# A decoder layer on eight cores: squares moved from GpSimd to ScalarE, key loads moved from SyncE's queue to GpSimd's, weight copies moved one slot later

## Chip, cores and metric

One Trainium2 chip, one program on all 8 NeuronCores, each with its own share of the sequence and no exchange between them. The time is the device time in microseconds of the slowest core. Each core has TensorE (PE, matrix products), VectorE (DVE), ScalarE (ACT, activation functions), GpSimd (POOL) and SyncE (SP, which here only issues DMAs); each executes its own list of instructions in order and waits at semaphores. DMAs are issued by SP, ACT and POOL, each from its place in its list.

## What is computed

One layer over x of 16384 rows and 1024 columns. The change touches the sums of squares of the first norm, the projections, the dilated attention and the first slots of the forgetting attention:

```
h = rmsnorm(x, g_mix_pre)
fq, fk, fv, fgate, dq, dk, dv = split(h @ w_in)
o_fox = forgetting_attention(fq, fk, fv, cumsum(log_sigmoid(fgate + b_f)))   # causal, 8 heads of 64
o_dil = dilated_attention(dq, dk, dv, rel_bias)                              # windows 128/512/2048, dilations 1/4/16, 8 heads
x = x + rmsnorm(concat(o_fox, o_dil) @ w_out, g_mix_post)
x = x + rmsnorm(memory_cross_attention(rmsnorm(x), rmsnorm(mem)), ...)
x = x + rmsnorm((silu(h @ w_gate) * (h @ w_up)) @ w_down, ...)
```

## The kernel before

Each core owns 2048 of the rows, as two chunks (X = 0 and 1), and goes through four stages. Every engine has one function per stage (`sp_own`, `pe_own`, `act_own`, ... for the first, `_dil`, `_fox` and `_tail` for the others), and the order in which these functions issue instructions is the order on the engine: nothing is scheduled by a tool.

**Projection (`*_own`).** Twelve blocks of 512 columns of the transposed x, `load_x(b)`, each 2 MB: blocks 0 to 7 give keys and values of the dilated attention (pieces `DK` and `DV`, four each), blocks 8 to 11, the core's own rows, 16 pieces more (`DQ`, `K`, `V`, `Q`) and the gates `F`. A piece is eight matrix products (L501, L498) into one of four PSUM banks; ACT evicts it (L545 to L559) and issues its store to DRAM from its own queue (a `DV` store: L550). For the norm, a block's x is squared into the single tile XSQ (POOL, L655), PE sums the squares with eight products (L466), ACT makes `RSTD` of the sum (Ln, Exp), and DVE multiplies x by it into `HT` (`normed`, L589), which the pieces read. PE's list for block b is: sum of squares of block b + 1, then the pieces of block b. XT, the tile of x, has two buffers, so `load_x(b)` waits for `normed(b - 2)`. The six slabs of w_in (`load_w`, 2 MB each) come in between on SP's queue, and DVE and ACT scale them by the norm's gain into WQD and WKV; `WSTAGE`, their two staging tiles, lie in DQ and QAB. From block 7 on SP also loads 16 tiles `XNE` of rows of x for the third stage, four between two loads of x; each but the first two waits until DVE has squared the tile two before it (`square_early`, L602), and DVE comes to these in its loop over blocks, after `ones_of`, which waits for the stores of `DV` of an earlier block.

**Dilated attention (`*_dil`).** Eight pairs of heads (chunk X, pair p), 11 units of scores each; PE writes the scores of unit n + 2 (L755) and then weighs the values of unit n. The keys of a pair, `load_keys(k)` into DKR (768 KB, two buffers), wait until the scores of pair k - 2 have been issued (s_ds); the values of two pairs, `load_values`, seven DMAs into VB (two buffers), wait until the products with the values of two pairs before are done (s_dp). All stand in one list on SP.

**Forgetting attention (`*_fox`).** 15 slots s of 1024 foreign keys, then the core's own. A slot has four groups g of 16 units; among its units PE projects the keys and values of the next slot (`group_pieces`), one PSUM bank for all of these, and DVE copies each piece out (`piece_out`, L1326, L1333) before PE may write the next. Between pieces DVE also forms `QSEL` (`choose`) and squares the tiles XN of a later slot (`square`, L1263), which SP loads two ahead. POOL issues the load of the slot's x, `load_xb(s + 2)` (L1465, 4 MB of float32 cast to 2 MB of bf16), and behind it six DRAM to DRAM copies of weights (`CASTS`, L1506) that cast them to bf16 for the last stage.

## Time and profile before

| | |
|---|---|
| time, median of 3 runs | 2712.61 us (2708.25 to 2802.55) |
| time of the profiled execution | 2711.86 us |
| its span on the slowest core (core 4) | 2710.2 us |
| PE busy | 2444.8 us, 90% of the span |
| ACT, DVE, POOL busy | 1664.3, 1088.7, 292.5 us |
| projection, last product (L487) | 377.89 us |
| dilated attention, first scores (L755) | 382.68 us |
| forgetting attention, first product (L1137) | 572.53 us |
| last stage, first product with w_out (L1684) | 2040.33 us |

All times in the text are microseconds from the start of the span of core 4 in this one execution. "L501" is line 501 of the kernel before. A share of busy time is an average over four stages that have different limits; a wait is read in its own stage.

### The profile page before, as it was taken

The numbers are of one execution on the slowest core, as the hardware profiler recorded it, in microseconds if no ns is written. First come the engines' busy times: TensorE is split into PE (matmuls) and PEld (weight loads), VectorE is DVE, ScalarE is ACT, GpSimd is POOL, SyncE is SP. The second block draws the span as 40 slices with busy tenths as digits, with TensorE's granted clock in tenths as the row PEclk, the third lists the DMA queues.
The fourth block names the chain that finished last, engine by engine and source line by source line (L and its number), as shares of the span: only waits on it lengthen the run. The fifth ranks groups of instructions, "written<-read, shape, count | busy, mean of one in ns | idle before, by whom it ended". The sixth has DMA issues, their size and how long they took to land.

```text
span 2710.2 us, 46390 instructions; the slowest of 8 cores (2686.5 to 2710.2 us)
## 1 busy us (share of the span) xinstructions
PE 2444.8 (90%) x16094; PEld 967.0 (36%) x16094; DVE 1088.7 (40%) x1533; ACT 1664.3 (61%) x2032; POOL 292.5 (11%) x328
## 2 busy tenths in 40 slices
PE   3979987787999999999999999998886799999997
PEld 1334445542233333333333333322332344444443
DVE  3564026662455555544333333222213443433421
ACT  2323346645788888888888888899773352424311
POOL 3332000030001111011110000000001201011011
PEclk8989987798999999999999999999996899999999
DMA  7964444437356543565534653113002136344454
GB/s 222 290 228 167 128 128 125 113 67 105 72 102 117 102 83 69 100 117 102 96 71 84 118 106 78 40 38 103 3 1 101 55 110 186 100 140 152 136 183 128
DMA packets 201599, 302.65 MB, mean 112 GB/s; under 512 B 58272, under 2 KB 109216, under 8 KB 201248
## 3 DMA queue, kind: packets, MB, share of 16 engines
q1 hardware_dynamic: 112944, 218.02, 25.9%
q0 software_dynamic: 70000, 61.74, 16.3%
q10 hardware_dynamic: 18432, 19.93, 2.1%
q8 instruction: 139, 2.28, 0.3%
q14 instruction: 84, 0.69, 0.1%
HBM read 324.68 MB, written 49.81 MB: 138 GB/s over the span
## 4 chain that ended last, share of the span: by engine, by line
PE 74%; DMA 8%; ACT 6%; issue 5%; DVE 4%; POOL 1%; SPq 1%; ACTq 0%; DVEq 0%; POOLq 0%
PE psall L1059 10%; PE psall L1099 9%; PE psall L1739 9%; PE psall L1036 8%; PE psall L1040 8%; PE psall L1110 6%; PE psall L1632 5%; PE psall L501 4%; DMA XN<-xns 3%; PE psall L498 2%; PE psall L1684 2%; PE psall L781 2%; DMA DQ<-w_a 2%; PE psall L755 1%; ACT P L1230 1%
## 5 line engine op out<-in xcount | busy, mean ns | idle before, releaser
L1230 ACT ACTIVATE P<-psall,RS 128x1024 bf16<-128x1024 f32 x960 | 1060.8, 1114 | 185.9 <-PE psall L1059 149.6
L1739 PE MATMUL psall<-HTf,WC 128*128 128x512 bf16 x1408 | 319.7, 383 | 1.5 <-ACT HTf L1809 1.3
L1099 PE MATMUL psall<-P,VW 128*64 128x512 bf16 x1920 | 299.2, 392 | 0.0
L1036 PE MATMUL psall<-XB,WKV 128*128 128x512 bf16 x960 | 252.5, 388 | 28.2 <-DVE VW L1333 16.8
L1040 PE MATMUL psall<-WKV,XB 128*128 128x512 bf16 x960 | 248.7, 384 | 7.3 <-DVE KT L1326 5.6
L1059 PE MATMUL psall<-QAB,KT 64*128 64x512 bf16 x1024 | 199.7, 386 | 11.5 <-ACT P L1230 11.5
L1333 DVE TENSOR_TENSOR VW<-psall,VS 128x512 bf16<-128x512 f32 x120 | 83.0, 691 | 301.4 <-PE psall L1040 301.4
L1739 PEld LDWEIGHTS psall<-HTf,WC 128*128 128x128 bf16 x1408 | 136.7, 99 | 168.7 <-issue 13.5
L1110 PE MATMUL psall<-P,WREP 128*32 128x512 bf16 x1920 | 192.0, 390 | 0.0
L1059 PE MATMUL psall<-QSEL,KT 64*128 64x512 bf16 x896 | 175.8, 389 | 1.9 <-ACT P L1230 1.8
L1326 DVE CAST KT<-psall 128x512 bf16<-128x512 f32 x120 | 82.9, 691 | 190.7 <-PE psall L1036 190.7
L1632 PE MATMUL psall<-WC,AT 128*128 128x512 bf16 x704 | 153.5, 379 | 2.7 <-DVE AT L1941 2.7
L1263 DVE SCALAR_TENSOR_TENSOR XN<-XN 128x1024 f32<-128x1024 f32 x104 | 126.7, 1218 | 67.5 <-DMA XN<-xns 67.5
L501 PE MATMUL psall<-HT,WQD 128*128 128x512 bf16 x640 | 143.3, 382 | 0.0
L1465 POOL DMA_DIRECT2D XB<-xTs x15 | 13.7, 912 | 1182.4 <-PE psall L1036 919.0
L846 DVE TENSOR_TENSOR PD<-ES,EB 128x1024 bf16<-128x1024 f32 x88 | 104.3, 1223 | 60.9 <-ACT ES L833 59.3
L1036 PEld LDWEIGHTS psall<-XB,WKV 128*128 128x128 bf16 x960 | 76.6, 99 | 143.9 <-issue 87.0
L1110 PEld LDWEIGHTS psall<-P,WREP 128*32 128x32 bf16 x1920 | 49.3, 93 | 198.1 <-issue 198.1
L1040 PEld LDWEIGHTS psall<-WKV,XB 128*128 128x128 bf16 x960 | 75.6, 98 | 119.4 <-issue 60.3
L833 ACT ACTIVATE ES<-psall 128x1024 f32<-128x1024 f32 x88 | 88.2, 1021 | 43.4 <-PE psall L755 39.8
L1059 PEld LDWEIGHTS psall<-QAB,KT 64*128 64x128 bf16 x1024 | 50.0, 92 | 170.8 <-issue 170.4
L1099 PEld LDWEIGHTS psall<-P,VW 128*64 128x64 bf16 x1920 | 67.6, 108 | 109.2 <-issue 109.2
(197 smaller groups left out, 2836.2 us busy)
## 6 DMA issues: line engine op xcount, KB each, us to landing
XN<-xns SPq DMA_DIRECT2D x104, 512.0 KB, 4.7
XB<-xTs POOLq DMA_DIRECT2D x15, 2048.0 KB, 21.6
XT<-xT SPq DMA_DIRECT2D x12, 2048.0 KB, 14.0
WC<-Wg_b SPq DMA_DIRECT2D x88, 256.0 KB, 2.6
WC<-Wu_b SPq DMA_DIRECT2D x88, 256.0 KB, 2.7
WC<-Wd_b SPq DMA_DIRECT2D x88, 256.0 KB, 2.7
DV_s<-ESV ACTq DMA_DIRECT2D x48, 192.0 KB, 5.8
XNE<-xns SPq DMA_DIRECT2D x16, 512.0 KB, 6.8
```

The source lines that it names most:

```text
L501: ins = e.matmul(PR_ps[k % 4], W[:, kc, col0:col0 + 128], H[:, kc, :], start=(kc == 0), stop=(kc == 7))
L833: e.activation(out=ES[n % 4], in_=PSALL[:, 1024 * (n % 2):1024 * (n % 2) + 1024], func=AF.Exp).then_inc(s_de, 1)
L846: e.tensor_tensor(out=PD[n % 6].rearrange("p (h b c) -> p h b c", h=2, c=w), in0=ES[n % 4].rearrange("p (h b c) -> p h b c", h=2, c=w), in ...
L1036: ins = e.matmul(ps, WKV[:, kc, 128 * p:128 * (p + 1)], X_[:, kc, 512 * half:512 * half + 512], start=(kc == 0), stop=(kc == 7))
L1040: ins = e.matmul(ps, X_[:, kc, 128 * kt:128 * (kt + 1)], WKV[:, kc, 512:1024], start=(kc == 0), stop=(kc == 7))
L1059: ins = e.matmul(S2[h], KT[r, p, 128 * kt:128 * (kt + 1)], Q[r, :], start=True, stop=True)
L1099: e.matmul(O_ps[half][64 * h:64 * h + 64, c0:512], V[:, 128 * p + 64 * h:128 * p + 64 * h + 64], PR[n % NRING][:, 512 * h + c0:512 * h + 5 ...
L1110: ins = e.matmul(DEN_ps[row:row + 32, c0:512], lhs, PR[n % NRING][:, 512 * h + c0:512 * h + 512], start=(kt == 0), stop=(kt == 7), skip_gr ...
L1230: e.activation(out=PR[n % NRING], in_=S2, func=AF.Exp, scale=RS[s % 2][:, kt:kt + 1]).then_inc(s_exp, 1)
L1263: e.scalar_tensor_tensor(out=XN[q % 2], in0=XN[q % 2], scalar=1.0, in1=XN[q % 2], op0=ALU.mult, op1=ALU.mult, accum_out=SS[s % 2][:, j:j + ...
L1632: ins = e.matmul(PSB[4 * hh + t], ATt[:, 2 * jp + a, 128 * t:128 * (t + 1)], WC[c % NWC][:, 512 * a:512 * (a + 1)], start=(jp == 0 and a = ...
L1739: ins = e.matmul(ps, WC[c % NWC][:, 128 * kc:128 * (kc + 1)], HT3[tb % 2][:, kc, :], start=(kc == 0), stop=(kc == 7))
```

## The change

Four things, with their lines in the diff.

1. The squares of the projection's x are an activation on ACT instead of a product on POOL. Block 0's stands first in ACT's list, block 1's after the first `RSTD`, and that of block b + 2 in block b, ahead of its fifth piece. The first two slabs of weights are scaled apart from each other, and PE's waits for them move from ahead of block 0 to its first `DK` and its first `DV` piece.
2. XT gets a third buffer (block to buffer: `XSLOT`), SP's first loads stand in another order (constants behind the first three x), and the scaling of the later slabs on DVE comes a block later.
3. The keys of pairs 2 to 7 are loaded from POOL's queue, the values stay on SP's. SP also no longer waits for the end of the stage before it loads the first XN.
4. In the third stage, DVE's `choose(0, 1)` to `choose(0, 3)` move from before slot 0 into its first group, and the copies of weights begin in slot 1.

```diff
-        XT = [v3(tile_in(pa, f"XT{i}", 8 * 512), 512) for i in range(2)]
+        XT01 = [v3(tile_in(pa, f"XT{i}", 8 * 512), 512) for i in range(2)]
...
+        XT = XT01 + [v3(tile_in(pe1, "XT2", 8 * 512), 512)]
...
+        XSLOT = (0, 1, 2, 0, 1, 2, 0, 1, 2, 0, 1, 0)
...
             def load_x(b):
-                if b >= 2:
-                    e.wait_ge(s_ht, b - 1)
+                if x_prev[b] is not None:
+                    e.wait_ge(s_ht, x_prev[b] + 1)
...
             load_w(0)
+            load_w(1)
+            load_x(1)
+            load_x(2)
             e.dma_start(out=SCAL, in_=scal_d).then_inc(d_const, 16)
...
-            e.wait_ge(d_gpre, 16)
-            for i in range(2):
+            def squares(b):
+                e.wait_ge(d_x[XSLOT[b]], 16 * x_nth[b])
+                if b >= 1:
+                    e.wait_ge(s_ss, b)
+                e.activation(out=XSQ, in_=XT[XSLOT[b]], func=AF.Square).then_inc(s_xsq, 1)
...
+            squares(0)
+            e.wait_ge(d_gpre, 16)
+            scaled_odd(0)
             rstd(0)
+            squares(1)
+            scaled_odd(1)
...
-                for kind, i, col0 in block_pieces(b):
+                for np_, (kind, i, col0) in enumerate(block_pieces(b)):
+                    if np_ == 4 and b + 2 < 12:
+                        squares(b + 2)
...
-                if b < 4:
-                    scaled(2 + b, range(8))
-                if b == 4:
+                if 1 <= b < 5:
+                    scaled(1 + b, range(8))
+                if b == 5:
...
-            for b in range(12):
-                e.wait_ge(d_x[b % 2], 16 * (b // 2 + 1))
-                if b >= 1:
-                    e.wait_ge(s_ss, b)
-                e.tensor_tensor(out=XSQ, in0=XT[b % 2], in1=XT[b % 2], op=ALU.mult).then_inc(s_xsq, 1)
...
-            load_values(e, 1)
-            for k in range(2, 8):
-                load_keys(e, k)
-                if k % 2 == 0 and k // 2 + 1 < 4:
-                    load_values(e, k // 2 + 1)
+            for k2 in range(1, 4):
+                load_values(e, k2)
...
         def pool_dil(e):
             projected(e)
+            for k in range(2, 8):
+                load_keys(e, k)
...
         def sp_fox(e):
-            diled(e)
...
-            for p in range(1, 4):
-                choose(0, p)
...
+                        if s == 0 and g == 0 and k >= 1:
+                            choose(0, k)
...
-                for src, dst in CASTS[per_slot * s:per_slot * (s + 1)]:
-                    e.dma_start(out=dst, in_=src).then_inc(d_wb, 16)
+                if s >= 1:
+                    for src, dst in CASTS[per_slot * (s - 1):per_slot * s]:
+                        e.dma_start(out=dst, in_=src).then_inc(d_wb, 16)
```

Where the instructions stand. First, ACT in the projection, block 8, from the eviction of the fourth `DK` piece to that of the second `DV` piece (EST and ESV are the eviction tiles, s_pr is PE's signal that a piece is in PSUM, d_x1 the landing of block 10's x). Before:

```order
L559 ACTIVATE EST<-psall 128x512 [waits s_pr,d_est3]
L567 DMA DK_s<-EST 128x512 [waits s_prfree]
L545 ACTIVATE ESV<-psall 128x4x64 [waits s_pr,s_esv,d_esv0]
L547 ACTIVATE ESV<-psall 128x4x64
L550 DMA DV_s<-ESV 128x768 [waits s_prfree]
```

Now:

```order
L580 ACTIVATE EST<-psall 128x512 [waits s_pr,d_est3]
L588 DMA DK_s<-EST 128x512 [waits s_prfree]
L529 ACTIVATE XSQ<-XT 128x4096 [waits d_x1,s_ss]
L566 ACTIVATE ESV<-psall 128x4x64 [waits s_pr,s_esv,d_esv0]
L568 ACTIVATE ESV<-psall 128x4x64
L571 DMA DV_s<-ESV 128x768 [waits s_prfree]
```

The square, with its wait for x, now stands between two evictions of one block; before, that wait was on POOL, ahead of nothing but the next square.

Second, the loads of the dilated attention on SP's queue, from the keys of pair 2 to those of pairs 3 and 4 (DKR keys, VB values). Before:

```order
L709 DMA DKR<-DK_s 128x3072 [waits s_ds]
L719 DMA VB<-DV_s 128x4x384 [waits s_dp]
L719 DMA VB<-DV_s 128x4x384 x2
L722 DMA VB<-DV_s 64x8x384 x2
L723 DMA VB<-DV_s 128x16x384
L725 DMA VB<-DV_s 128x9x384
L709 DMA DKR<-DK_s 128x3072 [waits s_ds] x2
```

Now, on POOL's queue:

```order
L726 DMA DKR<-DK_s 128x3072 [waits s_ds] x5
L1480 DMA XB<-xTs 128x8x1024 [waits s_dp]
L1480 DMA XB<-xTs 128x8x1024
```

The keys have nothing between them any more; behind them stand the first two loads of x of the third stage.

Third, POOL's list in slots 0 and 1 of the forgetting attention (XB the slot's x, WREP a copy of the value weights, the rest the copies of weights). Before:

```order
L1465 DMA XB<-xTs 128x8x1024 [waits s_ctp,s_pj]
L1474 CAST WREP<-WS 128x2048 [waits s_ga]
L1506 DMA Wout_b<-w_out 64x16384
L1506 DMA Wxq_b<-w_xq 16x16384
L1506 DMA Wxk_b<-w_xk 16x16384
L1506 DMA Wxv_b<-w_xv 16x16384
L1506 DMA Wxo_b<-w_xo 16x16384
L1506 DMA Wg_b<-w_gate 1024x1x128
L1465 DMA XB<-xTs 128x8x1024 [waits s_pj]
L1474 CAST WREP<-WS 128x2048 [waits s_ga,s_pv]
L1506 DMA Wu_b<-w_up 1024x1x128
```

Now:

```order
L1480 DMA XB<-xTs 128x8x1024 [waits s_ctp,s_pj]
L1489 CAST WREP<-WS 128x2048 [waits s_ga]
L1480 DMA XB<-xTs 128x8x1024 [waits s_pj]
L1489 CAST WREP<-WS 128x2048 [waits s_ga,s_pv]
L1522 DMA Wout_b<-w_out 64x16384
L1522 DMA Wxq_b<-w_xq 16x16384
L1522 DMA Wxk_b<-w_xk 16x16384
L1522 DMA Wxv_b<-w_xv 16x16384
L1522 DMA Wxo_b<-w_xo 16x16384
L1522 DMA Wg_b<-w_gate 1024x1x128
```

The first six copies, five of them in rows of 16384 elements, stand behind the x and WREP of slot 1 instead of those of slot 0, in the same order.

## Rows read from the trace of the kernel before

**Rows 1.** Waits of TensorE, 0 to 380 us: total us, times, longest us.

```profile
PE psall L466 <- POOL XSQ L655: 67.7, 9, 22.2
```

**Rows 2.** The one line of GpSimd's squares: min/median/max ns, first and last start.

```profile
L655 POOL TENSOR_TENSOR XSQ<-XT x12: 7002/7014/8457, 15.1 to 263.6; 128x4096 bf16<-128x4096 f32 x12
```

**Rows 3.** Timeline, first two blocks: start us, us, engine, line, what [idle before <-releaser].

```profile
36.75 7.17 POOL L655 TENSOR_TENSOR XSQ<-XT 128x4096 bf16<-128x4096 f32 x1 [14.66 <-DMA XT<-xT]
...
47.54 7.88 PE L501 MATMUL psall<-HT,WQD 128*128 128x512 bf16 x32
```

**Rows 4.** Timeline, blocks 6 to 9.

```profile
176.36 7.01 POOL L655 TENSOR_TENSOR XSQ<-XT 128x4096 bf16<-128x4096 f32 x1 [25.28 <-DMA XT<-xT]
177.74 6.72 DVE L602 SCALAR_TENSOR_TENSOR XNE<-XNE 128x1024 f32<-128x1024 f32 x1 [4.71 <-DMA XNE<-xns]
183.62 3.57 PE L466 MATMUL psall<-XSQ,ONESB 128*128 128x512 bf16 x8 [12.45 <-POOL XSQ L655]
...
186.99 8.12 PE L501 MATMUL psall<-HT,WQD 128*128 128x512 bf16 x32
...
197.29 7.01 POOL L655 TENSOR_TENSOR XSQ<-XT 128x4096 bf16<-128x4096 f32 x1 [13.92 <-DMA XT<-xT]
...
206.28 7.07 PE L501 MATMUL psall<-HT,WQD 128*128 128x512 bf16 x32
...
248.52 1.89 PE L466 MATMUL psall<-XSQ,ONESB 128*128 128x512 bf16 x8
...
250.25 7.07 PE L501 MATMUL psall<-HT,WQD 128*128 128x512 bf16 x32
...
263.63 7.01 POOL L655 TENSOR_TENSOR XSQ<-XT 128x4096 bf16<-128x4096 f32 x1 [34.55 <-DMA XT<-xT]
```

**Rows 5.** Chain that ended last, 125 to 210 us: start us, us, what.

```profile
156.57 1.85 DMA DV_s<-ESV
```

**Rows 6.** Windows: stretch, length, busy us of each engine, PEclk, DMA share, GB/s.

```profile
76.00:130.00 54.00, 47.24 (x211) 20.61 (x210) 24.34 (x54) 18.09 (x40) 21.25 (x4) 0.97 0.93 302
```

**Rows 7.** Timeline of ScalarE, start of the last stage.

```profile
2040.17 1.06 ACT L1787 ACTIVATE SQJ<-MEMX 128x1024 bf16<-128x1024 f32 x1 [1.07 <-DVE QAB L1399]
```

**Rows 8.** Waits of TensorE, 378 to 570 us.

```profile
PE psall L755 <- DMA DKR<-DK_s: 21.1, 2, 10.7
```

**Rows 9.** Timeline of TensorE, one marker instruction per pair of heads.

```profile
425.60 1.25 PE L755 MATMUL psall<-DQ,DKR 64*64 64x64 bf16 x32
...
457.08 1.24 PE L755 MATMUL psall<-DQ,DKR 64*64 64x64 bf16 x32
...
476.87 1.25 PE L755 MATMUL psall<-DQ,DKR 64*64 64x64 bf16 x32
```

**Rows 10.** Timeline of the SP queue, same stretch.

```profile
443.03 4.53 SPq L709 DMA_DIRECT2D DKR<-DK_s  x2
```

**Rows 11.** Tile DKR, all its loads.

```profile
DMA to landing us min/median/max: 4.1/8.5/11.4
```

**Rows 12.** Tile XB, the two loads issued inside 520 to 590 us.

```profile
DMA to landing us min/median/max: 18.4/23.3/28.1
```

**Rows 13.** Timeline of TensorE, start of the third stage.

```profile
609.86 1.02 PE L1040 MATMUL psall<-WKV,XB 128*128 128x512 bf16 x4 [1.70 <-DVE VW L1333]
```

**Rows 14.** Timeline of VectorE, slots 0 and 1.

```profile
662.65 1.22 DVE L1263 SCALAR_TENSOR_TENSOR XN<-XN 128x1024 f32<-128x1024 f32 x1 [21.07 <-DMA XN<-xns]
...
756.08 1.23 DVE L1263 SCALAR_TENSOR_TENSOR XN<-XN 128x1024 f32<-128x1024 f32 x1 [4.50 <-DMA XN<-xns]
```

**Rows 15.** Timeline of GpSimd, loads of x for slots 2, 3 and 4.

```profile
624.99 0.92 POOL L1465 DMA_DIRECT2D XB<-xTs  x1 [18.73 <-PE psall L1036]
...
734.94 0.92 POOL L1465 DMA_DIRECT2D XB<-xTs  x1 [99.87 <-PE psall L1036]
...
819.82 0.91 POOL L1465 DMA_DIRECT2D XB<-xTs  x1 [73.25 <-PE psall L1036]
```

**Rows 16.** DMA issues: count, KB each, median us to landing.

```profile
Wout_b<-w_out POOLq DMA_DIRECT2D x1, 2048.0 KB, 34.7
```

More of the change, by code:

```diff
@@ L378, in build_program @@
         s_wav, s_waa = sem("s_wav"), sem("s_waa")
-        d_x = [sem(f"d_x{i}") for i in range(2)]
+        d_x = [sem(f"d_x{i}") for i in range(3)]
         s_xsq, s_ss, s_ln, s_rstd, s_ht = [sem(n) for n in ("s_xsq", "s_ss", "s_ln", "s_rstd", "s_ht")]
@@ L403, in build_program @@
         G_ps0 = PSB[5]
+        XSLOT = (0, 1, 2, 0, 1, 2, 0, 1, 2, 0, 1, 0)
+        x_prev = {b: max([a for a in range(b) if XSLOT[a] == XSLOT[b]], default=None) for b in range(12)}
+        x_nth = {b: len([a for a in range(b) if XSLOT[a] == XSLOT[b]]) + 1 for b in range(12)}
         def wdest(i):
@@ L410, in load_x @@
             def load_x(b):
-                if b >= 2:
-                    e.wait_ge(s_ht, b - 1)
+                if x_prev[b] is not None:
+                    e.wait_ge(s_ht, x_prev[b] + 1)
                 src = xT0[b // 2].rearrange("(k p) n -> p k n", p=128)[:, :, 512 * (b % 2):512 * (b % 2) + 512]
-                e.dma_start(out=XT[b % 2], in_=src).then_inc(d_x[b % 2], 16)
+                e.dma_start(out=XT[XSLOT[b]], in_=src).then_inc(d_x[XSLOT[b]], 16)
             def load_w(i):
@@ L424, in sp_own @@
             load_w(0)
+            load_w(1)
+            load_x(1)
+            load_x(2)
             e.dma_start(out=SCAL, in_=scal_d).then_inc(d_const, 16)
             e.dma_start(out=BFB, in_=bfb_d).then_inc(d_const, 16)
-            load_w(1)
-            load_x(1)
             e.dma_start(out=IDF, in_=tri_d[:, 0:128]).then_inc(d_const, 16)
@@ L434, in sp_own @@
             e.dma_start(out=SCD, in_=scd_d).then_inc(d_const, 16)
-            load_x(2)
+            load_x(3)
             load_w(2)
-            load_x(3)
+            load_x(4)
             load_w(3)
+            load_x(5)
+            load_w(4)
             e.dma_start(out=GST, in_=w_a_v[:, :, 3072:3080]).then_inc(d_gst, 16)
-            load_x(4)
-            load_w(4)
-            load_x(5)
+            load_x(6)
             load_w(5)
-            for b in range(6, 12):
+            for b in range(7, 12):
                 load_x(b)
@@ L470, in pe_own @@
             sum_of_squares(0)
-            e.wait_ge(s_wav, 2)
-            e.wait_ge(s_waa, 2)
             n = 0
@@ L481, in pe_own @@
                 for kind, i, col0 in block_pieces(b):
+                    if b == 0 and i == 0:
+                        e.wait_ge(s_wav, 1 + (kind == "DV"))
+                        e.wait_ge(s_waa, 1 + (kind == "DV"))
                     if kind == "F":
@@ L515, in rstd, with scaled_odd @@
                 e.activation(out=RSTD, in_=LN, func=AF.Exp, scale=-0.5).then_inc(s_rstd, 1)
-            e.wait_ge(d_gpre, 16)
-            for i in range(2):
+            def squares(b):
[3 more added lines that the diff above has]
+                e.activation(out=XSQ, in_=XT[XSLOT[b]], func=AF.Square).then_inc(s_xsq, 1)
+            def scaled_odd(i):
                 e.wait_ge(d_w[i], 16)
@@ L588, in normed @@
                 for kc in range(8):
-                    ins = e.tensor_tensor(out=HT[b % 2][:, kc, :], in0=XT[b % 2][:, kc, :], in1=RSTD, op=ALU.mult)
+                    ins = e.tensor_tensor(out=HT[b % 2][:, kc, :], in0=XT[XSLOT[b]][:, kc, :], in1=RSTD, op=ALU.mult)
                 ins.then_inc(s_ht, 1)
@@ L616, in dve_own @@
             scaled(0, range(0, 8, 2))
+            normed(0)
             scaled(1, range(0, 8, 2))
-            normed(0)
             e.wait_ge(d_const, 128)
@@ L674, in build_program @@
         d_dk = [sem(f"d_dk{i}") for i in range(2)]
+        d_dkp = [sem(f"d_dkp{i}") for i in range(2)]
         d_vb = [sem(f"d_vb{i}") for i in range(2)]
@@ L708, in load_keys @@
                 e.wait_ge(s_ds, 11 * (k - 1))
-            e.dma_start(out=DKR[k % 2], in_=DK_s[X][p]).then_inc(d_dk[k % 2], 16)
+            e.dma_start(out=DKR[k % 2], in_=DK_s[X][p]).then_inc((d_dk if k < 2 else d_dkp)[k % 2], 16)
         def load_values(e, k2):
@@ L746, in scores @@
                 if n % 11 == 0:
-                    e.wait_ge(d_dk[k % 2], 16 * (k // 2 + 1))
+                    e.wait_ge((d_dk if k < 2 else d_dkp)[k % 2], 16 * max(k // 2, 1))
                 if n >= 2:
```

## The prediction

> **What bounds the kernel now.** I read the waits of TensorE stage by stage first, then the timeline around each long wait, then the chain that ended last, to see what stood behind the engine that was named. PE is busy for 90% of the span, so only its idle stretches can be won, and the change reaches three places with such stretches. In the projection PE waits 67.7 us for POOL's squares [rows 1]; each takes 7.0 us [rows 2], but before most of them POOL itself waits for x [rows 4], so the squares are only the last link. In the dilated attention PE waits twice for keys, 21.1 us in all [rows 8], and SP issues the late keys at 443.03, the moment PE wants them [rows 10]. In slot 0 of the forgetting attention DVE waits 21.07 us for an XN, in slot 1 it waits 4.50 [rows 14]; the slot takes 109.95 us from load of x to load of x, the next one 84.88 [rows 15].
>
> **Projection.** What an ACT square costs the trace of before shows only for a quarter of the size: 1.06 us for 1024 elements [rows 7], with the same kinds of operands. Four times that is 4.2, which counts the fixed part four times; I take 4.0, so 3 us less than on POOL. Its table is no cost: that square runs straight behind Ln and Exp of the stage before it.
>
> Start: PE needs the sum of squares of blocks 0 and 1 ahead of block 0, so x of block 1 decides. It lands at 36.75 [rows 3], behind the same three big loads as now. Then 4.0 of square and 3.6 of cold sum (behind 12.45 of idle time the eight products at 183.62 took 3.57, without it those at 248.52 took 1.89 [rows 4]; I call the first cold): block 0 starts at 44.4 instead of 47.5, a gain of 3.1.
>
> Blocks 1 to 5: a block of eight pieces is twice 7.07 [rows 4] and a sum of 1.8, 15.9 us. Do loads keep up, now that three buffers let x run ahead? From x of block 1 to x of block 7 SP's queue holds six x and four slabs, 21.0 MB, with 0.7 MB of constants and, from four blocks, 5.2 MB of stores. At the 302 GB/s of the dense stretch [rows 6] that is 89 us, so x of block 7 lands at 126. Block 5 starts at 44.4 + 5 x 15.9 = 123.9 and ACT wants that x half a block later, at 131. The loads hold, with 5 us to spare, and PE alone sets these blocks. ACT has the room: two evictions a piece leave the square inside the time of three or four pieces, which the four banks cover.
>
> From block 6 on the third buffer is worth nothing, since the loads of x stand behind the XNE, and these behind DVE's squares, behind `ones_of`, behind the last store of `DV` of block 5. Before, from that store (156.57 [rows 5]) to the landing of x of block 8 (176.36 [rows 4]) it took 19.8 us. Now that store comes at 123.9 + 14.1 + 0.9 = 138.9, so x lands at 158.7, is squared at 162.7 and summed, cold, at 166.3: block 7 starts there instead of at 186.99, 20.7 earlier. The next x landed 20.9 later (197.29); 5.5 of these were one of DVE's squares, 6.72 instead of 1.22 because POOL was squaring beside it [rows 4, 14]. Without that it lands at 174.1, its square is done at 178.4, PE has finished block 7 at 181.5, and block 8 starts at 183.3 instead of 206.28: **23.0 earlier**.
>
> Then the new place of the wait costs something. In block 8 ACT squares block 10's x behind the fourth piece, and that x comes by the same chain, 19.8 after the last store of block 7. That store is at 182.8, so x lands at 202.6, and the fifth piece is evicted 4.0 + 0.8 later, at 207.4. Behind the waiting square are all evictions of ACT; PE fills its four banks up to 183.3 + 14.1 = 197.4 and stands still for 10.0. Cold again, it loses 1.7 in the sum and 1.05 in the first half block (8.12 against 7.07 [rows 4]): 12.8 in all. Before, this wait was hidden, because POOL's square had the whole of block 8. In block 9 the x landed 13.4 after the start (263.63 less 250.25 [rows 4]), because its XNE wait for the gates of block 8; so the fifth piece is evicted at 18.2 instead of 14.1, 4.1 and some coldness, 5.5. Blocks 10 and 11 have no squares. Projection: -23.0 + 12.8 + 5.5 = **-4.7**. Its bounds are -23 (both new waits hidden) and +5 (the load of x of block 7 late by 10).
>
> **Dilated attention.** From marker to marker a pair with late keys takes 31.48, the next one 19.79 [rows 9]: 11.7 too much, and there are two of these [rows 8]. SP could not issue the keys of pair 3 while it waited, at their head, to load values, although their own wait ends a pair earlier. On POOL nothing is ahead of them: they are issued a pair, 19.8 us, before PE wants them, and on SP the slowest landed in 11.4 [rows 11]. So **-23.4**. What is next late? The values, whose two buffers gave no wait before; they keep their queue, and lose only 11.7 of their lead per stall. POOL's first loads of x wait for later products than the last keys do, so they are not held up. What a load of this kind costs on POOL's queue no row shows; its bounds are the 4.1 of a quiet load on SP and the 28.1 of the slower of two loads of x there [rows 12], which are cast and fetch five times as much. I take something near the first: below 19.8 it costs nothing.
>
> **Forgetting attention.** The three `choose` before slot 0 make PE wait 1.70 [rows 13] and delay units a little: -2, between 0 and -4. They go between pieces where DVE waits for PE.
>
> The copies: slot 0 is 109.95 - 84.88 = 25.1 longer than slot 1. Slot 0's list begins with w_out, 34.7 us in flight [rows 16]; slot 1's copies are small, and DVE waits 4.50. The change does not split the first list, nor put it where nothing waits: slot 1 has the same six copies behind the same WREP, and the same XN two ahead. I expect slot 0 to lose its 25.1 and **slot 1 to gain them: 0**. The small copies that it had go to slot 2, which shows no loss with such a list. Bounds: -25 and +3 (slot 1 has more work on DVE).
>
> The Trainium skill speaks against that, in "DMA: Bandwidth & Descriptors", section "Queues, rings and completion order": an engine takes turns between queues, a packet at a time. By this rule XN would get every second packet whatever the copies are, and the cost in slot 1 would be near the 4.50 wait, a sum lower by 25. The trace does not bear it out for slot 0, where DVE waited 21.07 [rows 14].
>
> **Sum.** -4.7 - 23.4 - 2 + 0 = -30.1 on 2711.86, the profiled execution's own time, which is 1.7 above its span and 0.7 below the median of 2712.61: **2682**, 1.1% faster. Two per cent, 54 us, is about what a measurement can tell from no change.
>
> **Rivals.**
>
> *The copies' stall goes away.* If slot 1 absorbs them, -25.1 more: 2657. For it: slot 1 already carries six copies at little cost. Against: these are small ones, and the list moves whole, with everything that met it in slot 0.
>
> *ACT does not wait in blocks 8 and 9.* If x of blocks 10 and 11 lands before the fourth piece, -18.3 more: 2664. For it: POOL no longer slows DVE, which stands in the chain of the loads. Against: for block 11 the chain runs through the gates at the end of block 8, which nothing moves. With both rivals, 2638.
>
> *The keys are late on POOL's queue (slower).* If they land as late as the slower load of x, 28.1 [rows 12], each of the six pairs 2 to 7 waits 8.3, and 1.2 for cold products: 57 instead of the 23.4 of now, +33.6. Sum: -4.7 + 33.6 - 2 = +27, 2739. It decides from a landing of about 24 on. For it: POOL writes these loads out itself, beside a DVE that is busy most of the time. Against: a fifth of the bytes, and no cast. The Trainium skill names a reason, in the same page, section "SWDGE vs HWDGE vs iDMA": descriptors that GpSimd writes lie in SBUF, where VectorE can lock it out, and loads from SP are immune. No row here shows keys issued in that way.
>
> *The change does not do what it says:* x of block 7 misses its time and the gain up to block 8 shrinks; that is in the bound of +5.
>
> **How the numbers follow.** Forecast 0.57, with its own range from 2672 to 2692; copies' stall gone 0.18; no wait in blocks 8 and 9 0.12; both 0.04; keys late 0.09. Faster by over 2%, that is below 2658: a little over half of the first rival (0.10), both (0.04), tails of the second and of the forecast (0.06): 0.20. Slower by over 2% needs keys landing above 30 us: 0.02. The rest, 0.78, within 2%. The range from 2646 to 2704 leaves out both together, the tail of the first rival and most of the slow one.
>
> **What the new profile would show.** Right: PE starts block 8 some 23 earlier, and then waits for ACT's evictions in the middle of blocks 8 and 9; no wait for DKR; slot 0 near 85 us and slot 1 near 110, with DVE waiting for XN there. Wrong: a slot 1 of about 85; no idle PE between the start of block 8 and the last product with the gates; any wait for DKR; values that come late after the keys are on time.

## The result and the profile after

The changed kernel takes 2691.99 us (median of 5 runs, 2689.0 to 2854.11); against the kernel before it is 0.9923 of its time, 95% interval 0.9905 to 0.994. On 2712.61 that is 21 us less, between 16 and 26; forecast were 30, and 2682. In some executions one die is granted a lower clock and takes longer; the ratios leave these out, and the row of the big copies in slot 13, whose profile is of such an execution, is from the four cores of the other die. The profiled execution took 2689.0, its span is 2687.4 on core 7; line numbers are now those of the changed kernel.

The stages are compared over all eight cores, since a single core can mislead: each number is the median of eight, read from the timelines of TensorE to about 0.1 (start to first scores; from there to the first product of the third stage; to the first product with w_out; to the end). The two rows without a ratio were timed too few times for one.

| kernel | ratio, 95% interval | projection | dilated | third | last | span |
|---|---|---|---|---|---|---|
| before | | 381.3 | 190.3 | 1457.5 | 666.1 | 2699.2 |
| changed | 0.9923, 0.9905 to 0.994 | 379.6 | 172.1 | 1459.0 | 666.1 | 2676.8 |
| keys on GpSimd alone | 0.9918, 0.9888 to 0.9948 | 382.9 | 168.6 | 1461.0 | 665.1 | 2680.8 |
| keys moved up on SP alone | 0.9903, 0.9866 to 0.994 | 382.8 | 169.4 | 1459.2 | 665.8 | 2676.8 |
| projection alone | 1.001, 0.9997 to 1.0023 | 381.2 | 192.0 | 1462.2 | 667.4 | 2703.6 |
| copies alone | 1.0005, 0.9992 to 1.0019 | 384.5 | 191.4 | 1456.1 | 664.6 | 2699.8 |
| changed, two buffers of x | 0.995, 0.993 to 0.997 | 382.0 | 171.9 | 1461.9 | 670.2 | 2684.2 |
| changed, late squares | 0.9853, 0.9822 to 0.9884 | 362.0 | 172.6 | 1463.8 | 667.0 | 2667.8 |
| changed, x ahead of XNE | 0.983, 0.9805 to 0.9855 | 355.4 | 170.4 | 1458.8 | 665.9 | 2652.8 |
| changed, list of copies turned | 0.9928, 0.9907 to 0.9948 | 379.9 | 172.0 | 1458.2 | 670.5 | 2679.8 |
| changed, "128 columns" | 0.992, 0.989 to 0.995 | 382.2 | 171.6 | 1461.3 | 669.1 | 2682.4 |
| changed, big copies in slot 13 (cores 4 to 7) | 0.9814, 0.9759 to 0.987 | 383.9 | 171.4 | 1436.2 | 671.5 | 2664.2 |
| changed, column blocks | 0.9869, 0.9848 to 0.9891 | 379.4 | 171.6 | 1444.2 | 670.3 | 2664.2 |
| changed, long rows split | | 380.4 | 171.6 | 1462.5 | 671.2 | 2686.0 |
| changed, w_out alone in slot 1 | | 380.9 | 171.5 | 1449.9 | 669.3 | 2670.2 |
| first combination | 0.9764, 0.9707 to 0.9822 | 367.8 | 170.9 | 1437.0 | 670.0 | 2646.4 |
| second combination | 0.9732, 0.9683 to 0.9781 | 346.6 | 171.4 | 1437.1 | 668.2 | 2624.8 |

The four kernels with the old projection read 381.3 to 384.5, and the last stage, which nothing here changes, 664.6 to 671.5: a few microseconds in one stage are scatter. The gain of the change is in the dilated stage, 18.2 of the 22.4 between the two median spans; the medians of the other stages move by less than 2 each and net to about nothing, so the other 4 can't be placed in a stage.

**Projection.** Waits of TensorE (total us, times, longest), then its timeline over blocks 7 to 9 (start us, us, engine, line, what, idle before and its releaser), answering [rows 1] and [rows 4]:

```profile
PE psall L473 <- ACT XSQ L529: 50.2, 4, 20.4
PE psall L509 <- ACT ESV L568: 14.8, 2, 10.0
```

```profile
160.92 3.54 PE L473 MATMUL psall<-XSQ,ONESB 128*128 128x512 bf16 x8 [9.48 <-ACT XSQ L529]
...
182.36 3.57 PE L473 MATMUL psall<-XSQ,ONESB 128*128 128x512 bf16 x8 [4.08 <-ACT XSQ L529]
185.72 8.30 PE L509 MATMUL psall<-HT,WQD 128*128 128x512 bf16 x32
...
210.94 9.31 PE L509 MATMUL psall<-HT,WQD 128*128 128x512 bf16 x32 [10.01 <-ACT ESV L568]
...
243.33 7.07 PE L509 MATMUL psall<-HT,WQD 128*128 128x512 bf16 x32
...
262.05 9.35 PE L509 MATMUL psall<-HT,WQD 128*128 128x512 bf16 x32 [4.74 <-ACT ESV L568]
```

Block 8 starts at 185.72 instead of 206.28, 20.6 earlier, and then the new wait appears, for an eviction (ESV) that stands behind ACT's square. From the start of block 8 to that of block 9 it is 57.61 (43.97 before), and block 9 starts 6.9 earlier than before; with the second wait the last product with the gates comes at 378.17, 0.3 later than before.

**Dilated stage.** Waits of TensorE ("issue" is idle time in which the profile shows nothing that the engine waited for), then one marker per pair, then the tile of keys, answering [rows 8], [rows 9] and [rows 11]:

```profile
PE psall L769 <- ACT ES L847: 13.9, 14, 6.5
PE psall L769 <- issue: 7.2, 4, 3.8
```

```profile
428.21 1.23 PE L769 MATMUL psall<-DQ,DKR 64*64 64x64 bf16 x32
450.66 1.23 PE L769 MATMUL psall<-DQ,DKR 64*64 64x64 bf16 x31 [1.94 <-issue]
470.88 1.23 PE L769 MATMUL psall<-DQ,DKR 64*64 64x64 bf16 x32
492.96 1.25 PE L769 MATMUL psall<-DQ,DKR 64*64 64x64 bf16 x32
513.14 1.26 PE L769 MATMUL psall<-DQ,DKR 64*64 64x64 bf16 x32
```

```profile
DMA to landing us min/median/max: 4.6/6.8/8.4
```

No wait for DKR is left, and the keys land in 8.4 at most. But pairs still alternate: 22.45, 20.22, 22.08, 20.18.

**Third stage.** GpSimd's loads of x, one a slot, and DVE's waits for XN, answering [rows 15] and [rows 14]:

```profile
608.80 0.92 POOL L1480 DMA_DIRECT2D XB<-xTs  x1 [17.95 <-PE psall L1051]
692.13 0.87 POOL L1480 DMA_DIRECT2D XB<-xTs  x1 [76.96 <-PE psall L1051]
801.61 0.93 POOL L1480 DMA_DIRECT2D XB<-xTs  x1 [99.27 <-PE psall L1051]
```

```profile
724.44 1.23 DVE L1278 SCALAR_TENSOR_TENSOR XN<-XN 128x1024 f32<-128x1024 f32 x1 [15.65 <-DMA XN<-xns]
747.06 1.23 DVE L1278 SCALAR_TENSOR_TENSOR XN<-XN 128x1024 f32<-128x1024 f32 x1 [12.70 <-DMA XN<-xns]
```

Slot 0 now takes 83.33 and slot 1 takes 109.48: the stall has moved with the list. Over eight cores slot 0 went from 102.7 to 83.3 and slot 1 from 83.4 to 106.3.

### The profile page after: what moved, and what is told of

It reads as the page before. It is cut to its first block, busy times and chain, and to the rows that moved or that the text cites. A ratio compares the mean times of both kernels' runs of the same rounds, so it can differ in the third digit from the quotient of the medians.

```text
span 2687.4 us, 46386 instructions; the slowest of 8 cores (2663.5 to 2687.4 us)
## 1 busy us (share of the span) xinstructions
PE 2446.9 (91%) x16094; PEld 968.1 (36%) x16094; DVE 1051.4 (39%) x1533; ACT 1705.3 (63%) x2044; POOL 207.2 (8%) x322
## 4 chain that ended last, share of the span: by engine, by line
PE 79%; ACT 6%; DMA 5%; issue 5%; DVE 3%; POOL 1%; SPq 0%; ACTq 0%; DVEq 0%; POOLq 0%
PE psall L1074 10%; PE psall L1114 10%; PE psall L1755 9%; PE psall L1051 9%; PE psall L1055 9%; PE psall L1125 6%; PE psall L1648 6%; PE psall L509 5%; PE psall L506 3%; DMA XT<-xT 3%; PE psall L795 2%; PE psall L1700 2%; DMA XN<-xns 2%; PE psall L769 2%; ACT P L1245 1%
## 5 line engine op out<-in xcount | busy, mean ns | idle before, releaser
L1051 PE MATMUL psall<-XB,WKV 128*128 128x512 bf16 x960 | 251.1, 386 | 22.1 <-DVE VW L1348 10.8
L1055 PE MATMUL psall<-WKV,XB 128*128 128x512 bf16 x960 | 248.7, 384 | 10.5 <-DVE KT L1341 10.5
L1125 PE MATMUL psall<-P,WREP 128*32 128x512 bf16 x1920 | 192.0, 390 | 0.0
L509 PE MATMUL psall<-HT,WQD 128*128 128x512 bf16 x640 | 147.8, 391 | 14.8 <-ACT ESV L568 14.8
L1055 PEld LDWEIGHTS psall<-WKV,XB 128*128 128x128 bf16 x960 | 75.6, 98 | 122.6 <-issue 63.5
L1074 PEld LDWEIGHTS psall<-QAB,KT 64*128 64x128 bf16 x1024 | 50.0, 92 | 171.3 <-issue 170.9
L1957 DVE TENSOR_TENSOR AT<-SG,psall 128x512 bf16<-128x512 f32 x88 | 60.1, 683 | 115.2 <-PE psall L1755 77.0
L1851 ACT ACTIVATE SG<-psall 128x512 f32<-128x512 f32 x88 | 51.9, 593 | 81.7 <-PE psall L1755 81.6
## 6 DMA issues: line engine op xcount, KB each, us to landing
DV_s<-ESV ACTq DMA_DIRECT2D x48, 192.0 KB, 5.3
```

The lines of the kernel that those rows point to most:

```text
L509: ins = e.matmul(PR_ps[k % 4], W[:, kc, col0:col0 + 128], H[:, kc, :], start=(kc == 0), stop=(kc == 7))
L1051: ins = e.matmul(ps, WKV[:, kc, 128 * p:128 * (p + 1)], X_[:, kc, 512 * half:512 * half + 512], start=(kc == 0), stop=(kc == 7))
L1055: ins = e.matmul(ps, X_[:, kc, 128 * kt:128 * (kt + 1)], WKV[:, kc, 512:1024], start=(kc == 0), stop=(kc == 7))
L1074: ins = e.matmul(S2[h], KT[r, p, 128 * kt:128 * (kt + 1)], Q[r, :], start=True, stop=True)
L1125: ins = e.matmul(DEN_ps[row:row + 32, c0:512], lhs, PR[n % NRING][:, 512 * h + c0:512 * h + 512], start=(kt == 0), stop=(kt == 7), skip_gr ...
```

## The experiments

The theory is the prediction's: the projection gives its gain back in blocks 8 and 9, the dilated stage keeps its gain, the stall of the copies only moves. The rivals are in each expectation. Where no kernel is named, the edit is to the changed kernel.

### The dilated stage

Keys on GpSimd's queue as the only edit to the kernel before (its lines are in the diff above).

> The kernel before with one thing changed: keys of pairs 2 to 7 on GpSimd's queue, values alone on SP's. Theory A (the changed kernel's dilated stage lost its two waits for keys, 20.7 us in the median core, and nothing else of it depends on the other edits): the stage from the first scores to the first product of the next stage takes 172 us in the median core against 190, with some 3 us more of idle time that the profile calls issue, and the whole 18 us less: about 2697 against 2715. Theory B (in the changed kernel the earlier edits disturb the stage, by traffic of the projection that ends later): here the stage takes 169 or less and the idle time called issue stays at 4.5.

Measured: 0.9918, as much as the whole change. Waits of TensorE, core 4:

```profile
PE psall L753 <- ACT ES L831: 13.2, 15, 4.5
PE psall L779 <- DVE DQ L855: 5.7, 5, 1.4
PE psall L753 <- issue: 4.5, 2, 3.8
```

The stage is 21.7 shorter than in the kernel before and 3.5 shorter than in the changed kernel, with idle time called issue at 6.5 in the median core. So A holds for the cause, and B is nearer in the size.

Then the same without GpSimd, in the kernel before:

```diff
                 load_keys(e, k)
-                if k % 2 == 0 and k // 2 + 1 < 4:
+                if k % 2 == 1 and k // 2 + 1 < 4:
                     load_values(e, k // 2 + 1)
```

> The kernel before with two lines of SP's list changed places: keys of pair 3 ahead of values 2, keys of pair 5 ahead of values 3; GpSimd issues none. Theory A (what mattered is the place of the keys behind a waiting load of values, not the queue): no wait for keys, the stage near 172 us, the whole 17 to 20 us less, about 2697. Theory B (it takes a queue of its own): a wait of 3 us or more is left at each pair with values ahead, since keys of pairs 4 and 6 are now behind 14 us of issuing values, and the stage takes 178 or more. If the idle time called issue is 4.5 here and 7 with GpSimd's queue, the queue costs that; if it is 7 in both, it comes with denser work of PE.

Measured: 0.9903, the stage at 169.4, no wait for keys (slowest landing on core 4: 10.0). A: the place behind a waiting load of values was the fault, and a swap of two lines cures it. Idle time called issue is 6.0 here, 6.5 with GpSimd's queue and 4.5 before: the queue is not what adds it.

### The projection

The new projection alone on the kernel before; the diff is the part of the change in the `*_own` functions.

> The kernel before with the projection of the changed kernel and nothing else of the change: squares on ACT, third buffer of x, slabs and loads in the new order; keys on SP, choose and copies where they were. Theory A (the projection's gain up to block 8 is given back in blocks 8 and 9, and the rest of the change is independent of it): the first scores come 1 to 4 us earlier than in the kernel before, the dilated stage keeps its two waits for keys, and the whole stays within 4 us of it (2712 to 2718). Theory B (the new projection also lowers the clock that PE is granted afterwards, as the 3.5 us between the dilated stages of the changed kernel and of the two runs with keys alone could mean): the dilated stage takes 193 or more against 190.3, and the whole is 0 to 5 us slower.

Measured: 1.001. A for the whole, but not its gain of 1 to 4: the first scores come at 381.2 against 381.3. Core 4 shows the two waits of ACT's evictions as in the changed kernel:

```profile
PE psall L473 <- ACT XSQ L529: 47.6, 4, 20.2
PE psall L509 <- ACT ESV L568: 15.9, 2, 11.6
```

The dilated stage's 192.0 is within the 187.4 to 194.0 of the eight cores before, and the run with the copies alone, which has the old projection, reads 191.4; so B isn't shown.

Two buffers: `XSLOT = (0, 1, 0, 1, ...)`.

> The changed kernel with two buffers of x in turn instead of three; everything else as it is. Theory A (the third buffer serves only blocks 1 to 5, and from block 6 on x stands behind the XNE): PE waits 0 to 3 us for squares in each of blocks 2 to 5, block 8 starts up to 8 us later, but the end of the projection moves less, by 0 to 5, because the waits in blocks 8 and 9 hang on other loads; the whole within 5 us of 2692. Theory B (the third buffer carries the start of block 8 at 186): block 8 starts after 198 and the whole is 10 us or more longer.

Measured: 0.995, about 7 us longer than the changed kernel; 2.4 of these are in the projection of the median core, the rest in stages that this edit doesn't touch. The result lies between A and B, nearer to A. Core 4 waits for squares 49.5 in 5 times and for evictions 12.2 in 2, together 61.7; in the changed kernel the same core has 47.6 and 15.9, together 63.5. On this core the third buffer ahead of the same chain of loads takes no waits away.

Late squares:

```diff
-                    if np_ == 4 and b + 2 < 12:
+                    if np_ == (14 if b >= 8 else 4) and b + 2 < 12:
```

> The changed kernel with ACT's squares of the x of blocks 10 and 11 behind the 14th piece of blocks 8 and 9 instead of behind the 4th; nothing else. Theory A (the projection's gain is given back because ACT's evictions stand behind a square that waits for x): PE no longer waits for ACT in the middle of blocks 8 and 9 (9.7 and 4.7 us in the changed kernel's slow core), the two cold half blocks of 9.3 become 7.07, and the last product with the gates comes 17 to 20 us earlier; about 2674 in all against 2692. Theory B (what arrives late in blocks 8 and 9 is something else that the waits only show): the waits move to the sum at the start of blocks 9 and 10, and the time stays within 4 us of 2692.

Measured: 0.9853; the projection ends 17.6 earlier, and on core 4 the wait for ESV has gone from the list:

```profile
PE psall L473 <- ACT XSQ L529: 56.0, 5, 19.8
```

A. What cost was the square's place in ACT's order, ahead of evictions, and not its length.

x ahead of XNE, on SP's queue:

```diff
             for b in range(7, 12):
                 load_x(b)
-                if b >= 7 and b < 11:
-                    for q in range(4 * (b - 7), 4 * (b - 6)):
+                if b >= 8:
+                    for q in range(4 * (b - 8), 4 * (b - 7)):
```

> The changed kernel with the loads of XNE one block later on SP's queue, so that x of block 8 is issued ahead of the first four XNE, x of block 9 ahead of the next four, and so on. Theory A (from block 6 on the third buffer is worth nothing because x stands behind the XNE): PE's waits for ACT's squares ahead of blocks 7 to 9 and for evictions in blocks 8 and 9 go, all twelve blocks are paced by PE, and the last product with the gates comes near 345 instead of 378 on the slow core: 28 to 33 us less, about 2661. Theory B (the loads are late because the DMA engines are full there, or ACT is the bound): at most 8 us less, with waits of the same sum in other places.

Measured: 0.983; the projection ends 24.2 earlier: A, a little short of its 28 to 33. What is left, on core 4:

```profile
139.81 2.71 PE L473 MATMUL psall<-XSQ,ONESB 128*128 128x512 bf16 x8 [3.77 <-ACT XSQ L529]
...
164.31 8.89 PE L509 MATMUL psall<-HT,WQD 128*128 128x512 bf16 x31 [5.38 <-DVE HT L610]
184.07 2.17 PE L509 MATMUL psall<-HT,WQD 128*128 128x512 bf16 x7 [2.24 <-DVE HT L610]
```

The next to be late is HT: DVE forms it behind squares whose XNE now lands later.

### The copies

The copies from slot 1 on as the only edit to the kernel before.

> The kernel before with the copies of weights from slot 1 on and nothing else of the change. Theory A (the stall goes with the big copies from slot 0 to slot 1): slot 0 takes 83 to 86 us instead of 102 to 110, slot 1 103 to 110 instead of 83 to 85, and the whole stays within 4 us of the kernel before. Theory B (slot 1 has more room than slot 0): slot 1 grows by no more than 12, and the whole is 10 to 15 us shorter.

Measured: 1.0005; A, with slot 1 a little under its 103 to 110 in the median core. On core 4:

```profile
633.47 0.91 POOL L1465 DMA_DIRECT2D XB<-xTs  x1 [18.74 <-PE psall L1036]
716.81 0.87 POOL L1465 DMA_DIRECT2D XB<-xTs  x1 [76.69 <-PE psall L1036]
821.47 0.93 POOL L1465 DMA_DIRECT2D XB<-xTs  x1 [94.46 <-PE psall L1036]
```

Slot 0 takes 83.34, slot 1 takes 104.66 (medians 83.3 and 101.4).

The list turned: `CASTS = CASTS[5:] + CASTS[:5]`.

> The changed kernel with the list of copies turned: the small ones from slot 1 on, six a slot as before, and the five big ones (w_out and the four of the cross attention) last, in slot 13, where no XN is loaded. Theory A (slot 1 is held by the big copies): slot 1 takes about 85 us instead of 109, no other slot grows, about 2668 in all against 2692. Theory B (any list of six in slot 1 meets the same XN): slot 1 stays above 100 and the time within 5 us of 2692. A third outcome: slot 1 is short, but the big copies delay slot 13, 14 or the first loads of the tail, and less than 12 us are left.

Measured: 0.9928. Slot 1 is short (83.4), but the 66 small copies fill eleven slots and not twelve, so the five big ones came in slot 12, where XN is still squared. There DVE, core 4:

```profile
1651.31 1.22 DVE L1279 SCALAR_TENSOR_TENSOR XN<-XN 128x1024 f32<-128x1024 f32 x1 [13.36 <-DMA XN<-xns]
1670.46 1.23 DVE L1279 SCALAR_TENSOR_TENSOR XN<-XN 128x1024 f32<-128x1024 f32 x1 [17.32 <-DMA XN<-xns]
```

So the five stand in a slot that was not meant, but it is a third place in which the stall follows them: A. Put right:

```diff
+        BIG, CASTS = CASTS[:5], CASTS[5:]
...
-                    for src, dst in CASTS[per_slot * (s - 1):per_slot * s]:
+                    for src, dst in BIG if s == 13 else CASTS[per_slot * (s - 1):per_slot * s]:
```

> The changed kernel with the copies divided anew: the 66 small ones six a slot in slots 1 to 11, none in slot 12, the five big ones in slot 13, where DVE has no XN left to square. The run with the list turned had put the five into slot 12 by its count, and the waits for XN had gone there. Theory A (the bytes of the five hold XN, wherever they meet it): all slots take 83 to 85 us, no long wait for XN in any, and the gain is kept to the end: 20 to 24 us less than the changed kernel, about 2669. Theory B (the time is given back by the end of the stage, whose loads then stand behind the copies): slots short, but waits of PE in slots 13 and 14 or ahead of the tail take over 10 us of it.

Measured: 0.9814; slots 0 and 1 at 83.3 and 83.4, and the third stage 22.8 shorter over its whole length (1436.2 on four cores; the two combinations below, with the same copies, read 1437.0 and 1437.1 on eight): A.

Rows of 128 columns, `w.rearrange("r (k c) -> r k c", c=128)` on both sides of the five copies.

> The changed kernel with the five big copies described as rows of 128 columns, as the gate and up weights are, instead of one long row each; the same bytes, the same slot 1, the same order. Theory A (the length of a row or packet decides whether XN gets its turn): DVE's waits for XN in slot 1 fall from 15.7 and 12.7 us to about 5, slot 1 takes 85 to 92 us, about 2670 in all. Theory B (the bytes of the list decide: 12.6 MB moved against 4.7 MB of the lists after it): slot 1 stays between 100 and 112 us and the time within 5 us of 2692.

Measured: 0.992, slot 1 at 106.2. It tells nothing of rows: adjoining pieces were joined again, and the trace of core 7 has the same 128 packets of 32768 bytes (a row of 16384 elements in bf16) as the changed kernel. Column blocks can't be joined:

```diff
+        for a, b, w in ((w_out_d, Wout_b, 512), (w_xq_d, Wxq_b, 128), (w_xk_d, Wxk_b, 128), (w_xv_d, Wxv_b, 128),
+                        (w_xo_d, Wxo_b, 512)):
+            for z in range(2):
+                BIG.append((a[:, w * z:w * z + w], b[:, w * z:w * z + w]))
```

> The changed kernel with each of the five big copies cut into two column blocks (512 columns of w_out and w_xo, 128 of the other three), so that the program has 1024 or 256 rows of 512 or 128 elements that cannot be joined, in place of rows of 16384; the same bytes, all in slot 1. Theory A (row length decides): slot 1 takes 85 to 92 us instead of 103 to 110 and the time is 15 to 24 us under the changed kernel's 2692. Theory B (bytes, or the time that the list takes, decide): slot 1 takes 100 us or more, and the time is within 5 us of 2692.

Measured: 0.9869; slot 1 at 90.6 in the median core (85.2 to 95.5), the third stage 14.8 shorter. GpSimd's DMA queue from 690 to 770 us on core 7 (packets, MB, share of 16 engines), first the changed kernel, then the column blocks:

```profile
q0 software_dynamic: 2288, 6.55, 62.6%
```

```profile
q0 software_dynamic: 10944, 6.55, 74.6%
```

The same 6.55 MB on GpSimd's queue, in 4.8 times as many packets. The trace has their sizes: the changed kernel's 128 packets of 32768 bytes take 4.2 us each (median), while a packet of XN's loads has 4096 bytes and takes 0.17; with the column blocks no packet on GpSimd's queue is over 2048 bytes, and these take 0.17. And the landing of all loads of XN on core 7, in the same order:

```profile
DMA to landing us min/median/max: 3.4/4.6/42.1
```

```profile
DMA to landing us min/median/max: 3.4/8.2/15.6
```

The usual XN is slower, the slowest far quicker (over eight cores 32.2 to 43.3 in the changed kernel, 14.8 to 17.9 with the column blocks). DVE waits no less in all (50.4 on this core from 540 to 1000 us, 41.0 in the changed kernel), but never over 8.95 at once:

```profile
737.92 1.22 DVE L1285 SCALAR_TENSOR_TENSOR XN<-XN 128x1024 f32<-128x1024 f32 x1 [8.95 <-DMA XN<-xns]
753.08 1.23 DVE L1285 SCALAR_TENSOR_TENSOR XN<-XN 128x1024 f32<-128x1024 f32 x1 [3.08 <-DMA XN<-xns]
```

Most of the short waits are made up before PE needs the next piece: it waits for DVE 4.9 in that slot, where it had waited 10.8 and 10.5. Two controls: w_out in four parts that keep their long rows (`w_out_d[256 * z:256 * z + 256, :]`), and w_out with five small copies in slot 1, the other four in slot 13.

> The changed kernel with w_out copied in four parts of 256 rows, each still joined to rows of 16384 elements; the other four as they are, all in slot 1. It is the control for the column blocks: if the number of copies mattered, slot 1 would shrink here too. By both theories slot 1 stays at 100 to 112 us.

> The changed kernel with w_out and five small copies in slot 1 and the other four big ones in slot 13. Theory A (the long rows of w_out stand ahead of XN): slot 1 keeps most of its stall, 97 to 105 us. Theory B (the stall goes with the bytes of the list): w_out is half of the big bytes and was 23 of the 40 us that the list took to land, so slot 1 takes 92 to 97 us.

Measured: slot 1 at 107.5 with the parts, so the number of copies isn't it; 96.3 with w_out alone (95.7 to 99.7 over eight cores), inside the 92 to 97 of theory B. So both count here: with rows as long as before, half of the big bytes keep 13 of the 23 us of stall (106.3 less 83.4), and with all the bytes in short rows 7 are left (90.6), two thirds less. What those 7 are is not shown.

### Versions

The first combination has x ahead of XNE, the big copies in slot 13, and DVE's squares of XNE a block later (`if 6 <= b < 10`).

> The version that the runs so far point to: the changed kernel with x ahead of XNE on SP's queue, DVE's squares of XNE one block later (blocks 6 to 9), and the five big copies in slot 13. Theory A: the projection ends 27 to 32 us earlier than in the changed kernel, because the waits of 5.4 and 2.2 us for HT that were left with x ahead go as well, and slot 1 gives 22: about 2640, 2.7% under the kernel before. Theory B (SP's queue now holds x of blocks 9 to 11 behind squares that come a block later): new waits for squares ahead of blocks 9 and 10, the projection gains no more than the 24 of the run with x ahead alone, about 2648 or more.

Measured: 0.9764, but the projection at 367.8, worse than with x ahead alone: B, though the waits are for evictions and not for squares. With XNE freed later, x of blocks 10 and 11 is late for ACT again, core 4:

```profile
195.76 9.28 PE L509 MATMUL psall<-HT,WQD 128*128 128x512 bf16 x32 [10.85 <-ACT ESV L568]
249.18 9.87 PE L509 MATMUL psall<-HT,WQD 128*128 128x512 bf16 x31 [7.08 <-ACT ESV L568]
```

The second adds the late squares to it.

> The version before this one (x ahead of XNE, squares of XNE in blocks 6 to 9, big copies in slot 13) with ACT's squares for blocks 10 and 11 behind the 14th piece, as in the run with late squares. Theory A: the two waits for evictions that came back (10.9 and 7.1 us with colder half blocks behind them) go, since x of these blocks lands 22 to 23 us after the start of blocks 8 and 9, and the 14th piece is reached after 24; no wait of PE is left between block 0 and the last gates, the projection ends near 347 in the median core against 368, and the whole is 20 us shorter: about 2631, 3.1% under the kernel before. Theory B: the sum of squares at the start of blocks 9 and 10 waits in their place, and less than 8 us are gained.

Measured: 0.9732, which is 2.7% and not 3.1% less than the kernel before; the projection ends at 346.6, 33 earlier than in the changed kernel: A. On core 4 TensorE waits in it only for the first two sums:

```profile
PE psall L473 <- ACT XSQ L529: 36.4, 2, 20.0
```

## Why the prediction was right or wrong

The direction, the order of the stages and the main mechanisms were as forecast, and the time fell into the range; the size was 9 too large, -30.1 for -21, outside the interval. The three single parts, each timed on the kernel before, give -22 (keys; -30 to -14 by its interval), +3 (projection) and +1 (copies): the change is its keys. Of the 9 that are missing 5 are in the dilated stage, 2 to 5 in the projection and 1 in `choose`.

**Dilated, -23.4: the term that was mis-sized.** It took 31.48 less 19.79 [rows 9] as the stall. But neighbouring pairs differ without a stall too: on core 7 it is now 22.45 against 20.22, and the long one is the one beside which values are loaded. The wait itself, 21.1 in two and 10.7 the longer [rows 8], was the number to take; it is 20.7 in the median core. Both runs with keys alone come out near it (21.7 and 20.9), partly by luck: PE's busy time in them, 142.8 and 143.1, happens to be 2 less than before, about what their issue time adds. In the changed kernel 18.2 are left. There idle time that the profile calls issue is 7.4 in the median core against 4.5 before, and PE's busy time is unchanged at 145.3. What adds the issue time is open; it is 6.5 and 6.0 in the runs with keys alone. The twelve profiles that have the new projection and the new key loads read 170.3 to 172.5, the two with keys alone 168.6 and 169.4; so some 1 to 4 us seem to go with the rest of the change, and which edit it is, no run separates. The slowest cores compare worse still, 176.0 against 189.9: PE is busy 150.4 there for the products that took 145.9 before. Windows of the stage on core 4 of the kernel before, then on cores 7 and 5 of the changed one (stretch, length, busy us of PE, PEld, DVE, ACT, POOL, PEclk, DMA share, GB/s):

```profile
382.68:572.53 189.85, 145.86 (x1984) 103.95 (x1985) 127.72 (x121) 120.36 (x140) 1.90 (x3) 0.81 0.55 136
...
382.95:558.97 176.02, 150.39 (x1984) 105.56 (x1985) 127.71 (x121) 120.47 (x140) 5.00 (x9) 0.82 0.62 153
...
382.23:555.01 172.78, 142.37 (x1984) 100.72 (x1985) 127.29 (x121) 119.95 (x140) 5.00 (x9) 0.87 0.61 156
```

In the changed kernel the same 1984 products take 8.0 us more on core 7, at a mean granted clock of 0.82 of full speed, a mixture of its two levels of 1.2 and 2.4 GHz, than on core 5 at 0.87, and the stage takes 3.2 more. A forecast made on one core's span carries that.

**Projection, -4.7: measured 0 to -3.** The squares took 3.62, not 4.0, and block 0 starts at 43.61 (forecast 44.4). Block 8 was to gain 23.0 and gained 20.6. The 5.5 of DVE's slow square [rows 4] did come off: from SP's issue of one x to the next it is 18.8 (143.39 to 162.21) instead of 24.5. But that x then took 16.3 to land (square at 178.49), not 11.2 as before. The new waits were 10.0 and 4.7, forecast 10.0 and 4.1; that the first fits to the tenth is luck, for the eight cores read 7.6 to 12.3 (and 3.6 to 4.9), and the store at 182.8 from which it was worked out should be 182.4 by the forecast's own terms. What they cost was 13.6 and 7.2 against 12.8 and 5.5: the half block behind each takes 9.3 instead of 7.07, where the trace of before had only 8.12 to show [rows 4], and the first half of block 8 takes 8.30. The 1.7 for a cold sum did not come: the sum behind block 8 took 1.89. That x stands behind XNE, and not for want of a buffer, is shown by x ahead of XNE (-24.2); two buffers (+2.4) put a bound on what the third one is worth.

**choose, -2:** from the first product of the third stage to the first scores of its slot 0 the median core takes 26.6 instead of 27.3, and 27.3 in most of the other kernels with this edit: at most 1.

**Copies, 0: right.** The stall of slot 0 (19.4 over a slot of 83.3) became 22.9 in slot 1, and the edit alone gives 1.0005. The prediction set the Trainium skill's rule ("DMA: Bandwidth & Descriptors", section "Queues, rings and completion order": an engine drains one whole packet of a queue and goes on to the next queue) against the row of 21.07 [rows 14]. The rule and the row don't exclude each other. In the changed kernel's slot 1, from 715 to 745 us on core 7, 107 packets of 32768 bytes and 155 of XN's 4096 began, so XN did get turns; but each turn of the other queue lasted 4.2 us against 0.17, and the large packets alone filled 0.89 of the 16 engines' time. An XN is 128 packets, 8 to an engine if they are spread evenly; 8 turns of 4.2 + 0.17 are 35 us, an estimate that lies within the 32.2 to 43.3 of the slowest landings. The error was to read the rule without asking how large the turns of the other queue are.

**The rivals.** The stall did not vanish; ACT did wait in blocks 8 and 9; keys landed in 8.0 to 9.0 at the slowest, core by core, where the slowest from SP alone took 9.8 to 11.4 ([rows 11] is core 4). Of the harm that the Trainium skill names for such loads (same page, section "SWDGE vs HWDGE vs iDMA") no run here shows any.

## What to carry to other kernels

Take a stall from the row that names its wait, not from the difference of two neighbours, which may differ for another reason; and check a term that comes from one core against the other seven. A faster square, another buffer or a later slot gains nothing as long as what stands ahead of it in an in-order queue stays there: swapping two lines on SP's queue did what a new queue did, and moving x ahead of XNE gained more than the whole change. Background copies beside a load that an engine waits for did less harm here in short rows, and none in a slot where nothing waits.

## What the runs showed of the hardware

- Beside copies in rows of 16384 elements on GpSimd's queue (packets of 32768 bytes, 4.2 us each) loads of 512 KB from SP's queue took up to 42.1 us to land on core 7; beside column blocks of the same bytes (packets of at most 2048 bytes), up to 15.6.
- A description in short rows that adjoin is joined again: the trace shows the same 128 packets of 32768 bytes, and their number stays as it was (2288 from 690 to 770 us on core 7, for 6.55 MB).
- Behind the 3.6 to 12.3 us in which PE stood still in blocks 8 and 9 of the changed kernel, the next 32 products of 512 columns took 8.5 to 9.8 us instead of 7.07 in 15 of 16 cases (8 cores, 2 blocks), and 7.07 behind the shortest; the trace of before had a milder case, 8.12 [rows 4].
